# A transformer step on 8 cores: last pair's stores moved over a stage boundary, own tiles' decays taken from pair decays, low query parts zero-padded

**Profile.** The page is one execution under the profiler, slowest core; times in us unless marked ns, Lnnn a source line. Parts: engine busy times, 40 slices in busy tenths (PEclk is TensorE's granted clock), DMA queues, the critical chain, the costliest instruction groups (busy, mean ns, idle before and its releaser), DMA issues. The chain is left out here.

```text
span 850.1 us, 14803 instructions; the slowest of 8 cores (831.1 to 850.1 us)
## 1 busy us (share of the span) xinstructions
PE 762.0 (90%) x5795; PEld 498.6 (59%) x5795; DVE 498.8 (59%) x907; ACT 360.9 (42%) x750; POOL 331.7 (39%) x302
## 2 busy tenths in 40 slices
PE   2888999799999999998989993899999999996894
PEld 2657788355555555555554551577877877663451
DVE  4666574245787484887297720667656566543255
ACT  4534352435327254174332313665556555444210
POOL 1225535111542724444321331754444456544511
PEclk9999999899999999999999996699999999998998
DMA  7445431404534357323712487542532722247400
GB/s 213 157 134 162 126 117 46 118 15 83 191 61 77 134 85 188 64 81 113 188 51 89 80 212 166 139 128 76 142 94 66 183 81 77 80 154 231 133 26 26
DMA packets 97211, 97.48 MB, mean 115 GB/s; under 512 B 37193, under 2 KB 80957, under 8 KB 96118
## 3 DMA queue, kind: packets, MB, share of 16 engines
q1 hardware_dynamic: 94582, 88.15, 38.9%
q0 software_dynamic: 2560, 8.39, 3.4%
HBM read 69.99 MB, written 26.52 MB: 114 GB/s over the span
## 5 line engine op out<-in xcount | busy, mean ns | idle before, releaser
L977 PE MATMUL ps<-hT_hi,c_w_hi 128*128 128x512 f16 (+1 forms) x480 | 164.2, 350 | 4.6 <-DVE c_w_lo L1211 4.3
L977 PE MATMUL ps<-hT_lo,c_w_hi 128*128 128x512 f16 (+1 forms) x480 | 164.2, 350 | 0.0
L977 PE MATMUL ps<-hT_hi,c_w_lo 128*128 128x512 f16 (+1 forms) x480 | 163.8, 350 | 0.0
L1485 POOL TENSOR_TENSOR c_w_lo<-w_raw,c_w_hi 128x1024 f16<-128x1024 f32 x23 | 64.0, 2785 | 136.7 <-ACT w_raw L1061 136.7
L545 PE MATMUL ps<-h_fronts,hT_hi 128*128 128x264 f16 (+2 forms) x296 | 85.1, 288 | 9.4 <-DVE h_kv L475 5.6
L545 PE MATMUL ps<-h_kv,hT_hi 128*128 128x264 f16 (+2 forms) x296 | 85.3, 288 | 0.0
L545 PE MATMUL ps<-h_fronts,hT_lo 128*128 128x264 f16 (+2 forms) x296 | 85.2, 288 | 0.0
L977 PEld LDWEIGHTS ps<-hT_hi,c_w_hi 128*128 128x128 f16 x480 | 47.6, 99 | 48.8 <-DVE c_w_lo L1211 4.4
L977 PEld LDWEIGHTS ps<-hT_hi,c_w_lo 128*128 128x128 f16 x480 | 47.5, 99 | 46.0 <-issue 1.1
L2219 POOL TENSOR_TENSOR f_a<-f_a,f_x 128x384 f32<-128x384 f32 (+1 forms) x48 | 45.0, 939 | 73.5 <-DVE f_x L2051 73.1
L977 PEld LDWEIGHTS ps<-hT_lo,c_w_hi 128*128 128x128 f16 x480 | 47.5, 99 | 43.3 <-issue 1.1
(11 more groups left out here) (431 smaller groups left out, 1685.0 us busy)
## 6 DMA issues: line engine op xcount, KB each, us to landing
w_raw<-w_blocks SPq DMA_DIRECT2D x24, 512.0 KB, 4.5
xin<-x SPq DMA_DIRECT2D x17, 512.0 KB, 4.7
h_fronts<-chan SPq DMA_DIRECT2D x12, 512.0 KB, 6.4
v_rows<-vb SPq DMA_DIRECT2D x17, 256.0 KB, 2.2
h_kv<-g_rows SPq DMA_DIRECT2D x4, 1088.0 KB, 19.8
chan<-h_fronts SPq DMA_DIRECT2D x4, 1088.0 KB, 6.5
chan<-c_y_k SPq DMA_DIRECT2D x4, 1088.0 KB, 9.7
k_split<-c_y_k SPq DMA_DIRECT2D x4, 1032.0 KB, 6.5
```

What stands on the lines that cost most here:

```text
L977: m = pe.matmul(ps[:, ci if full else OWN_BANK, 0:width], pairs[n % 3][a][:, c, :], src[b][:, c, c0:c0 + width], start=(c == 0 and k == 0) ...
L1485: pool.tensor_tensor(pairs[n % 3][1][:, :, :], raw[n % 2][:, :, :], pairs[n % 3][0][:, :, :], ALU.subtract).then_inc(w_low, 1)
```

**Old kernel.**

| what | value |
|---|---|
| measured, median of 3 | 877.18 us (852.97 to 901.18) |
| the profiled execution | 851.88 us, span of its slowest core 850.1 us |
| spans of the cores | 831.1 to 850.1 us |
| mean granted TensorE clock | 0.961 to 0.976 |
| TensorE (PE) busy | 762.0 us, 90% |
| VectorE (DVE) busy | 498.8 us, 59% |
| ScalarE (ACT) busy | 360.9 us, 42% |
| GpSimd (POOL) busy | 331.7 us, 39% |
| moved by DMA | 97.48 MB |

**Task.**

```python
def _gdn_chunked(q, k, v, g, beta, s0, chunk):
    ...
    g = jnp.cumsum(blocks(g), axis=-1)
    decay = jnp.exp(jnp.where(causal, g[..., :, None] - g[..., None, :], -jnp.inf))
    kb = k * beta[..., None]
    m = jnp.where(strict, jnp.einsum('bnhid,bnhjd->bnhij', kb, k) * decay, 0.0)
    ...                                     # (I + m) is inverted, chunk by chunk
    qk = jnp.einsum('bnhid,bnhjd->bnhij', q, k) * decay
    qd = q * jnp.exp(g)[..., None]
    kd = k * jnp.exp(gl[..., None] - g)[..., None]

    def step(s, xs):
        u_c, w_c, qk_c, qd_c, kd_c, gl_c = xs
        v_new = u_c - jnp.einsum('bhck,bhkv->bhcv', w_c, s)
        o = jnp.einsum('bhck,bhkv->bhcv', qd_c, s) + jnp.einsum('bhij,bhjv->bhiv', qk_c, v_new)
        s = s * jnp.exp(gl_c)[..., None, None] + jnp.einsum('bhck,bhcv->bhkv', kd_c, v_new)
        return s, o

def _sb_block(q, k, v, q_pos, k_pos, bias):
    z = jnp.einsum('bqhd,bkhd->bhqk', q, k) * (SB_HEAD_DIM ** -0.5) + bias[None, :, None, None]
    vis = k_pos[None, :] < q_pos[:, None]
    log_keep = jnp.where(vis, jax.nn.log_sigmoid(-z), 0.0)
    after = lax.cumsum(log_keep, axis=3, reverse=True) - log_keep
    a = jnp.where(vis, jnp.exp(jax.nn.log_sigmoid(z) + after), 0.0)
    return jnp.einsum('bhqk,bkhd->bqhd', a, v)
```

**Modification.** The last pair's stores (split keys, split queries, the three outputs of new keys) are issued in the joined stage, from tiles that both stages keep: `late` holds the split keys, `Q6` the split queries, `rhs` the turned keys. The joined stage's first writers of those tiles wait for the stores. The values of pair 0 and front 2 are loaded at the channel stage's end. The own tiles' decays are no longer computed at the start of the joined stage on GpSimd and ScalarE; the channel stage takes them head by head from the absolute differences that it has, masks them, stores them to DRAM, and the joined stage loads them and the exponentials of the rows right after front 5. The low query part is loaded once per head of a pair into one half of a 128-row tile whose other half is zero. Sixteen matmuls at the end of the channel stage, whose results nobody reads, are left out.

```diff
 class Homes:
-    FRONTS = 2
+    FRONTS = 3
...
+        self.late, self.rhs, self.Q6 = p.sb("h_late", [P, TOK]), p.sb("d_rhs", [P, GH, P]), p.sb("d_Q6", [P, GH, P // 2])
...
-KEYS_COUNT = 16 * 9
+KEYS_COUNT = 16 * 10
 def load_pair_keys(p, sp, pair, k, q_high, q_low, done):
...
-    sp.dma_start(q_low[:, :], p.q_split[pair, 1]).then_inc(done, 16)
+        sp.dma_start(q_low[own, e, :], p.q_split[pair, 1, own, :]).then_inc(done, 16)
...
 # channel stage, sync
+            def store_own(h):
+                sp.wait_ge(own_masked, START + h + 1)
+                for o in range(OWN_TILES):
+                    sp.dma_start(p.own_E[o, :, h, :], own_E[:, o, :]).then_inc(own_stored, 16)
+                if h == 0:
+                    sp.wait_ge(g_grown, START + 1)
+                    sp.dma_start(p.eg_rows, g_row[:, :]).then_inc(eg_stored, 16)
...
+                if n in (7, 10, 13, 16):
+                    store_own(n // 3 - 2)
...
             sp.wait_ge(sk_stored, START + 32)
             homes.load_keys(p, sp)
-
-            sp.wait_ge(inverses_stored, START + 16 * 4 * BLOCKS)
-            homes.load_own(p, sp)
             sp.wait_ge(cs_out, START + 3)
...
-            store_pair(PAIRS - 1)
+
             sp.wait_ge(inverses_stored, START + 16 * 4 * BLOCKS)
+            homes.load_values(p, sp)
+            homes.load_front(p, sp, 2)
             sp.wait_ge(first_stored, START + 32)
             sp.wait_ge(s_stored, START + 16)
-            sp.wait_ge(k_stored, START + 16 * GH)
-            sp.wait_ge(v_stored, START + 16 * GH)
-            sp.wait_ge(sk_stored, START + 32 * PAIRS)
-            sp.wait_ge(k_given, START + 48 * PAIRS)
+            sp.wait_ge(own_stored, START + 16 * OWN_TILES * GH)
+            sp.wait_ge(eg_stored, START + 16)
+
+            sp.wait_ge(sk_stored, START + 32 * (PAIRS - 1))
+            sp.wait_ge(k_given, START + 48 * (PAIRS - 1))
             sp.wait_ge(cs_stored, START + 96)
...
 # channel stage, tensor
-            for n in range(16):
-                pe.matmul(ps[:, SUM_BANK + 1, :], hT[0][:, n % KC, 0:P], hT[0][:, n % KC, 0:512], start=True, stop=True)
...
 # channel stage, scalar, pair_decays
                 act.wait_ge(absolute, START + h + 1)
+
+                after(act, own_stored, 16 * OWN_TILES * h)
+                act.activation(own_E, e[:, OWN_AT[0]::OWN_AT[0], :], ACT.Exp, scale=-1.0).then_inc(own_made, 1)
+                act.wait_ge(own_made, START + h + 1)
                 act.activation(e[:, :, :], e[:, :, :], ACT.Exp, scale=-1.0).then_inc(E_ready, 1)
...
 # channel stage, gpsimd
+            def own_decays(h):
+                pool.wait_ge(own_made, START + h + 1)
+                pool.tensor_tensor(own_E, own_E, p.utri.unsqueeze(1).broadcast_to([P, OWN_TILES, P]), ALU.mult).then_inc(own_masked, 1)
...
 # joined stage, sync
             load_level(0)
-            ahead.load_values(p, sp, 0)
+            store_last_rows()
             load_level(1)
-            load_front(2)
             load_level(2)
             ahead.load_keys(p, sp, 1)
+            ahead.load_values(p, sp, 1)
+            load_front(3)
+            store_last_keys()
             samples.load_table(p, sp)
-
-            sp.wait_ge(s["own_grown"], START + OWN_TILES)
-            sp.wait_ge(s["own_differed"], START + OWN_TILES)
             for t in range(LEVEL_RING, NT):
-                load_front(t)
                 if t == 4:
-                    ahead.load_values(p, sp, 1)
+
+                    sp.wait_ge(last_k_stored, START + 16)
+                if t > 3:
+                    load_front(t)
+                if t == 5:
+                    load_own()
                 load_level(t)
...
 # joined stage, tensor, scores
-                half = HEADS[e]
                 pe.matmul(z(u), ahead.q_high[hp % 2][:, e, own_q], k[hp % 2][:, e, lo:hi], start=True, stop=False)
-                m = pe.matmul(z(u), ahead.q_low[hp % 2][half, own_q], k[hp % 2][half, e, lo:hi], start=False, stop=i > 0)
+                m = pe.matmul(z(u), ahead.q_low[hp % 2][:, e, own_q], k[hp % 2][:, e, lo:hi], start=False, stop=i > 0)
...
 # joined stage, vector
+            for low in ahead.q_low:
+                for e in range(2):
+                    dve.memset(low[HEADS[1 - e], e, :], 0.0).then_inc(q_padded, 1)
...
 # joined stage, scalar
-            for o in range(OWN_TILES):
-                own_grown(o)
-            for o in range(OWN_TILES):
-                own_decays(o)
...
 # joined stage, gpsimd
-            for o in range(OWN_TILES):
-                own_differences(o)
...
-                if n + 3 in range(OWN_TILES):
-                    own_products(n + 3)
+                if n - 3 in range(OWN_TILES):
+                    own_products(n - 3)
```

More of the change, by code:

```diff
@@ L132, in __init__ @@
         self.v_rows = scratch("v_rows", (NT, P, HALF))
-        self.g_rows = scratch("g_rows", (NT * GH, P))
+        self.g_rows, self.eg_rows = scratch("g_rows", (NT * GH, P)), scratch("eg_rows", (NT * GH, P))
+        self.own_E = scratch("own_E", (OWN_TILES, P, GH, P))
         self.mats = scratch("mats", (NT, P, 3, GH, BLK))
@@ L242, in __init__ @@
         self.even, self.odd = self.kv[:, 0:TOK], self.kv[:, TOK:2 * TOK]
-        self.q_high, self.q_low = p.sb("f_q_high0", [P, 2, OWN_TOK], F16), p.sb("f_q_low0", [P, OWN_TOK], F16)
+        self.q_high, self.q_low = p.sb("f_q_high0", [P, 2, OWN_TOK], F16), p.sb("f_q_low0", [P, 2, OWN_TOK], F16)
         self.k = self.even[:, 0:N_META + SEQ].bitcast(F16).rearrange("p (e l) -> p e l", e=2)
-        self.own_rows = [self.y_v[:, HALF * (2 + o):HALF * (3 + o)].rearrange("p (h n) -> p h n", h=GH) for o in range(OWN_TILES)]
+        self.late, self.rhs, self.Q6 = p.sb("h_late", [P, TOK]), p.sb("d_rhs", [P, GH, P]), p.sb("d_Q6", [P, GH, P // 2])
@@ L247, in front @@
     def front(self, b):
-        return self.fronts[:, 2 * HALF * b:2 * HALF * (b + 1)].rearrange("p (c n) -> p c n", n=P)
+        home, at = (self.fronts, b) if b < 4 else (self.late, b - 4)
+        return home[:, 2 * HALF * at:2 * HALF * (at + 1)].rearrange("p (c n) -> p c n", n=P)
     def sems(self, p):
         self.front_loaded = [p.kept_sem(f"d_front{b}_loaded") for b in range(self.FRONTS)]
-        self.own_loaded, self.keys_loaded = p.kept_sem("d_own_loaded"), p.kept_sem("pk_even_loaded")
@@ L253, in sems @@
[L253 to L261, removed]
+        self.values_loaded, self.keys_loaded = p.kept_sem("pv_even_loaded"), p.kept_sem("pk_even_loaded")
@@ L263, in load_keys, with load_front, load_values @@
+        self.all_sems = self.front_loaded + [self.values_loaded, self.keys_loaded]
+    def load_front(self, p, sp, t):
+        sp.dma_start(self.front(t), p.chan[0:2 * GH].rearrange("c p n -> p c n")[:, :, t * P:t * P + P]).then_inc(self.front_loaded[t], 16)
     def load_keys(self, p, sp):
         load_pair_keys(p, sp, 0, self.k, self.q_high, self.q_low, self.keys_loaded)
-KEYS_COUNT = 16 * 9
+    def load_values(self, p, sp):
+        load_pair_values(p, sp, 0, self.odd.rearrange("p (t n) -> p t n", n=P), self.values_loaded)
@@ L270, in load_pair_keys, with load_pair_values @@
+def load_pair_values(p, sp, pair, v, done):
+    cols = p.v_rows[:, :, P * pair:P * pair + P]
+    sp.dma_start(v[:, :, :], cols.rearrange("t p n -> p t n")).then_inc(done, 16)
+KEYS_COUNT = 16 * 10
 def load_pair_keys(p, sp, pair, k, q_high, q_low, done):
@@ L325, in token_major @@
         gain = w_raw[:, :, 0:D]
-        ln16 = p.sb("ln16", [16, P], stack=st)
+        ln16 = homes.q_low[0:16, :, :].rearrange("p e n -> p (e n)").bitcast(F32)[:, 0:P]
         rows7 = p.sb("rows7", [7, CB, P], stack=st)
@@ L331, in token_major @@
         xh = [xh2[:, 0, :], xh2[:, 1, :], spare[1][:, 0:D]]
-        h32 = [p.sb(f"h32_{b}", [P, KC, P], stack=st) for b in range(2)]
+        h32 = [homes.late[:, D * b:D * b + D].rearrange("p (c n) -> p c n", n=P) for b in range(2)]
         vb = p.sb("vb", [P, 2, HALF], stack=st)
@@ L670, in channel_projections @@
     lengths, inverse_lengths = p.sem("lengths"), p.sem("inverse_lengths")
+    own_made, own_masked, own_stored, g_grown, eg_stored = (p.sem(n) for n in ("own_made", "own_masked", "own_stored", "g_grown", "eg_stored"))
     sb_high, sb_low, sk_stored = p.sem("sb_high"), p.sem("sb_low"), p.sem("sb_split_stored")
@@ L694, in channel_projections @@
         pre = {"k": homes.pre_k, "v": tile("pre_v", P, TOK), "q": tile("pre_q", P, OWN)}
-        y = {"k": tile("y_k", P, TOK), "v": homes.y_v}
+        y = {"k": homes.late[:, :], "v": homes.y_v}
         E = [e.rearrange("p (t n) -> p t n", n=P) for e in (homes.even, homes.odd)]
@@ L707, in channel_projections @@
         T = T_flat[:, 0:2 * BLK * BLK].rearrange("p (i g j) -> p i g j", i=BLK, g=2)
-        first = [tile(n, GH, N_META, N_META) for n in ("A_first", "T_first")]
+        firsts = tile("firsts", NT * GH, 2 * N_META * N_META)
```

(91 more changed lines are left out.)

9 lines of the change are left out of this document (1 added, 8 removed).

**Effect.** Run time went down by 2.7%.

The kernel became faster: 0.973 of the time before (95% interval 0.967 to 0.980), which is about 830 us (828.6 and 831.0 in two executions) where the kernel before takes 852. In some executions the cores of one die show a lower clock and the time is longer; the ratio leaves them out, and the kernel with both score matmuls on 64 rows, which was met only so (863 to 865 us), is read on cores 0 to 3 alone.

A forecast was written before the change was run, and what follows sets the result against it. The prediction took the kernel to be bound by a drain around the hand-over from the channel stage to the joined stage. Its terms summed as 8 + 5 - 3 - 1 + 8 = 17 us off some 852: 835 us, range 821 to 858.

The forecast's parts named there:

- The total: Whole kernel: 17 us off some 852, so about 835 us.
- The padding: Score matmuls, low query part zero-padded to 128 rows: 13 us of TensorE, 8 counted, as some is hidden by waits.
- the 64-row weight load: Low score matmul: its 64-row weight load seems not to overlap, some 0.1 us, 64 times, and about as much again after.
- The stores taken out of the drain: Hand-over from channel to joined stage: last pair's stores no longer awaited there, 8 us gained.
- the stage's start: Joined stage: starts some 6 us after the last transposes, at about 516.5 instead of 524.58.
- The own decays: Joined stage's start: first gate needs only its 1.28 us table load, not 6.1 us; about 5 us gained.
- The moved transfers: Just after the hand-over: stores and early value load stand before the first inverse levels, 3 us lost.
- The channel stage: Channel stage: the pair decays' extra work hides behind TensorE, 1 us lost.
- faster by over 2%: Whole kernel: outcome given a chance of 0.55, against 0.40 for within 2% and 0.05 for slower by over 2%.

**Why the prediction was right, and where its terms were off.**

The main cause of the gain is the zero-padding of the low query part. With the low score matmul alone put back on 64 rows, the kernel took 0.991 of the time before instead of 0.973, and the joined stage, from its first to its last score matmul, took 217.8 us instead of 205.5. With the padding alone added to the kernel before, the time fell to 0.987, and that stretch from 222.8 to 208.6 us. So the padding is 12 to 14 of the 17.3 us that this stretch lost. Of the gain in the kernel's own time, 0.027, it is between half (0.013, added alone) and two thirds (0.018, taken out alone); added alone it also made the gap before the first score matmul 1.0 us longer.

- **The total.** 17 us off and 835 us were forecast; the ratio says 0.027 x 852 = 23, with 17 and 28 at its ends, and the mean of the spans 19. The terms had the right signs, and all five were off in size.
- **The padding, 8 us forecast, 12 to 14 measured: under-sized.** In microseconds this term was furthest off. I had counted 13 us of TensorE time (0.1 us at each of two places, 64 units) and then taken part of it off as hidden by waits. Nothing is hidden: in steady running (the second and third pair of attention heads, 32 of the 64 units) the stretch takes 112.2 to 112.3 us in every kernel that pads and 119.7 to 120.1 in the two that do not, 0.23 to 0.24 us a unit, no less than the 0.21 us between matmul starts. TensorE is the pace there, and all of its time counts.
- **Why it costs.** I had put it to the 64-row weight load. The runs sharpen this. With both score matmuls on 64 rows, the second one starts 0.12 us after the first at 272 columns and 0.17 at 384, as two 128-row matmuls do (0.12 and 0.16), while the 128-row load behind them waits. In these traces a weight load overlaps the matmul in flight if both use the same rows, and waits if the number of rows changes. The wait is 0.10 us whatever the columns: from the high to the low matmul 0.22, 0.26 and 0.31 us at 272, 384 and 512 columns, where the padded ones have 0.12, 0.16 and 0.21. The Trainium skill, in TensorEngine Tiling (Array Packing), Key Properties, says that changing the tiling mode, and not just the tile, drains TensorE; these traces agree, with 0.26 instead of 0.16 us from matmul to matmul of 384 columns. The Trainium skill's TensorE: Matmul & The Clock Gate, Part 3, The mechanism, has a weight load overlap matmuls in flight only where the row group differs, and a few lines above also lets it run ahead into a background weight buffer; here loads on the same 128 rows began with the matmul ahead of them (602.84 us both), so the measurement decides against the first.
- **The stores taken out of the drain, 8 us forecast, 5.3 measured for the whole gap: over-sized.** The step that failed is the stage's start, put at 6 to 7 us after the last transposes; the first score matmul came 7.9 us after them (mean of the cores). There are three reasons. The forecast was read on core 5 alone, which had the longest gap before: there it fell by 8.4 us (14.8 to 6.4), while the mean fell from 13.2 to 7.9. The first score matmul now also waits 1.1 us into the stage for the zeroing of the query tiles. And the sum had no term for SyncE, which issues the transfers: the change adds the load of front 2 behind all others, SyncE takes 1.6 to 3.0 us to issue it, and the joined stage begins 2.08 to 2.10 us after that issue ends (rows below). With the stores put back the gap was 12.0 us, so they are 4.1 of it; with the own rows' loads put back, and front 2 loaded later, it was 10.8. The two overlap.
- **The own decays, 5 us forecast, 3.5 measured.** On core 0 the first gate starts 2.3 us into the stage; with the decays put back at the stage's start it was 6.1, and first to last score matmul took 209.0 us instead of 205.5. What was missed is that the first gate, after its table load, still waits 1.0 us for the first score matmuls.
- **The moved transfers, 3 us of loss forecast: not found.** With the stores out of the joined stage again, first to last score matmul was 204.7 us against 205.5, which leaves them some 0.8, no more than such means differ by. The earlier load of values was not tried by itself.
- **The channel stage, 1 us of loss forecast, 2.9 measured.** I took the pair decays' extra work to hide behind TensorE. It does not fully: on core 0 TensorE's waits for VectorE's decayed key products went from 1.5 to 4.4 us between 190 and 400 us. With that work taken out again the stage was 2.1 us shorter. These are single traces, and cores differ by up to 6 us there, so this term is known to a microsecond or two.

SyncE's last issue of the channel stage and its first of the joined stage, on core 0, first of the kernel after, then with the last pair's stores put back into the channel stage:

```profile
515.23 3.00 SPq L259 DMA_DIRECT2D h_fronts<-chan  x1
520.32 0.34 SPq L1813 DMA_DIRECT2D d_dense<-mats  x1
```

```profile
519.74 3.39 SPq L259 DMA_DIRECT2D h_fronts<-chan  x1
525.22 0.34 SPq L1813 DMA_DIRECT2D d_dense<-mats  x1
```

From the end of the one to the start of the other it is 2.09 us in both, and 2.08 to 2.10 on each of the 32 cores of the four kernels that issue front 2's load last. In the three that do not, it is 4.5 to 8.9 us and differs from core to core, as one expects of transfers that are still awaited. So after the change it is SyncE's issuing, and no longer a store that has to land, that sets the stage's start. That is read from the traces; a kernel without the early load of front 2 but with the rest of the change was not tried.

The forecast of faster by over 2% held in part by luck: 17 us of 852 is 2.0%, on the line itself, and an under-sized gain and an over-sized one, with smaller misses, nearly cancelled. It did not hold because each term was right.

**What to carry to other kernels.**

Look for matmuls whose number of rows differs from that of their neighbours: if their weight load starts only when the matmul ahead has ended, zero-padding the contraction to the neighbours' rows removes the wait on the way in and on the way out, at no cost in columns; the zeroing must be done before the first such matmul. Where TensorE sets the pace, such waits are paid in full, even if the page of the profile calls the engine busy. At a stage's end, move the last stores across the barrier, but count the issue time of what is issued there as well: here a load meant to save time later (front 2's) became the last thing that the stage waits for. And take the length of a gap as a mean of the cores, not from the slowest one.

**What the hardware did that I had not expected.**

The wait at a change of rows costs as much in leaving 64 rows as in entering them: 0.27 and 0.26 us where 0.16 is normal at 384 columns. It does not shrink with longer matmuls: 0.10 us at 272, 384 and 512 columns.

The joined stage began 2.08 to 2.10 us after SyncE's last issue on all 32 cores of the kernels that load front 2 last, while the DMA engines of core 0 stood idle from 516 to 517 us in the kernel after: at that point issuing was the bound, not moving.

The granted clock fell in the gap in both kernels, and on core 0 the kernel after got it back sooner. There, busy us of PE, PEld, DVE, ACT, POOL, then PEclk, DMA share and GB/s, of the kernel before and then after:

```profile
515.00:520.00 5.00, 0.00 (x0) 0.00 (x0) 0.00 (x0) 0.00 (x0) 0.00 (x0) 0.79 0.99 216
520.00:525.00 5.00, 1.02 (x2) 0.20 (x2) 0.82 (x4) 1.06 (x1) 0.76 (x3) 0.50 0.29 95
525.00:530.00 5.00, 2.36 (x9) 0.98 (x8) 0.34 (x4) 4.91 (x8) 1.57 (x2) 0.50 0.81 232
530.00:535.00 5.00, 2.31 (x7) 1.05 (x7) 2.94 (x3) 3.57 (x7) 2.29 (x2) 0.50 0.99 291
535.00:540.00 5.00, 4.56 (x15) 2.09 (x15) 3.49 (x4) 3.89 (x11) 4.79 (x6) 0.50 1.06 224
```

```profile
515.00:520.00 5.00, 0.00 (x0) 0.00 (x0) 0.00 (x0) 0.00 (x0) 0.00 (x0) 0.50 0.56 165
520.00:525.00 5.00, 2.93 (x10) 1.44 (x10) 2.87 (x12) 3.67 (x5) 0.33 (x2) 0.56 1.12 279
525.00:530.00 5.00, 2.82 (x15) 1.33 (x16) 3.84 (x5) 4.12 (x10) 4.63 (x4) 1.00 0.88 231
530.00:535.00 5.00, 4.62 (x30) 3.21 (x31) 3.25 (x4) 2.35 (x5) 3.59 (x4) 0.66 0.65 156
```

Before, TensorE stayed at its lower level (1.2 GHz) through 540 us; after, it was back at 2.4 GHz for 525 to 530, fell once more in part of the next 5 us, and then stayed up to 555. The first 16 units went from 45.0 to 38.3 us, and some of that may be this. How much was not tried by itself. For the sixteen matmuls left out at the channel stage's end no cost shows: of two kernels that both make the own decays at the joined stage's start, the one that still has them took 42.1 us for the first 16 units (the kernel before with the padding alone) and the one without took 42.3, though the two differ in their stores and loads as well.
